# The last tile by token halves, and an earlier layer norm in the first tile

## The edit

The last tile leaves `stage_O`, `norm2`, `stage_F` and `norm3` for a new function, `last_end`. It runs projection O in two halves of 256 tokens and starts the norm of the first half within the second. The first five groups of the first MLP product are done together for each half, with the contraction index as the outer loop; three more groups of each half follow, and the other 24 at full width. Of the second MLP product six groups are at full width and two by halves. The eighth chunk's squares aren't added on GpSimd but enter the sum as a second matmul into the same PSUM bank. The final norm of a half sums into columns (tokens on the partitions), takes the root of 128x2 values and spreads them by a diagonal matrix and a matmul. In tile 0 the convolution's banks are given back in the first gate stage, and the layer norm's steps begin after group 2 instead of group 4 of the second gate stage.

```diff
-        dgb = [sb(f"dgb{i}", [128, 1, 128]) for i in range(NDGB)]; dgbB = bufs("dgb", NDGB)
+        dgb = [sb(f"dgb{i}", [128, 2, 128]) for i in range(NDGB)]; dgbB = bufs("dgb", NDGB)
...
+        def last_end(t):
+            b = t % 2
+            H = NT // 2
+            xHB, sHB, rHB = bufs("xh", NCH), bufs("sh", NCH), bufs("rh", 32)
+            accH = (accNB, Buf("accNh"))
+            xB = (xTB[b], xHB)
+            s_B = (sB, sHB)
+
...
+            def sq_last(j, hf):
+                c0 = hf * H
+                t_, tB_ = get_tmp("q")
+                S.op("act", lambda e: e.activation(out=t_[:, 0:H], in_=xv(j, c0, c0 + H), func=AF.Square), reads=[xB[hf][j]], writes=[tB_])
+                xtra[hf] = (t_, tB_)
+
+            def n2(hf):
+                ps, pB = get_ps(True)
+                c0 = hf * H
+                x_, xB_ = xtra[hf]
+                S.op("pe", lambda e: e.matmul(ps[:, 0:H], lhsT=oned[:, :], rhs=accN[:, c0:c0 + H], start=True, stop=False),
+                     reads=[onedB, accH[hf]], writes=[pB])
+                S.op("pe", lambda e: e.matmul(ps[:, 0:H], lhsT=oned[:, :], rhs=x_[:, 0:H], start=False, stop=True),
+                     reads=[onedB, xB_], writes=[pB])
+                S.op("act", lambda e: e.activation(out=ps[:, 0:H], in_=ps[:, 0:H], func=AF.Ln, bias=epst[:, 0:1], scale=1.0),
+                     reads=[pB, epsB], writes=[pB])
+                S.op("act", lambda e: e.activation(out=ps[:, 0:H], in_=ps[:, 0:H], func=AF.Exp, scale=-0.5), reads=[pB], writes=[pB])
+                yield
+                for j in range(NCH):
+                    t_, tB_ = get_tmp("n")
+                    S.op("dve", lambda e, j=j, t_=t_: e.tensor_tensor(out=t_[:, 0:H], in0=xv(j, c0, c0 + H), in1=ps[:, 0:H], op=ALU.mult),
+                         reads=[xB[hf][j], pB], writes=[tB_])
+                    S.op("act", lambda e, j=j, t_=t_: e.activation(out=s_t[:, j, c0:c0 + H], in_=t_[:, 0:H], func=AF.Identity,
+                                                                   bias=mcol(SH2, j), scale=mcol(SC2, j)),
+                         reads=[tB_, modB[SH2], modB[SC2]], writes=[s_B[hf][j]])
+                    if j in (1, 3, 5):
+                        yield
+                unhold(pB)
...
+            def n3(hf):
+                ps, pB = get_ps()
+                c0 = hf * H
+                x_, xB_ = xtra[hf]
+                for q in range(2):
+                    S.op("pe", lambda e, q=q: e.matmul(ps[:, q:q + 1], lhsT=accN[:, c0 + q * 128:c0 + (q + 1) * 128], rhs=oned[:, 0:1],
+                                                       start=True, stop=False), reads=[accH[hf], onedB], writes=[pB])
+                    S.op("pe", lambda e, q=q: e.matmul(ps[:, q:q + 1], lhsT=x_[:, q * 128:(q + 1) * 128], rhs=oned[:, 0:1],
+                                                       start=False, stop=True), reads=[xB_, onedB], writes=[pB])
+                st_, stB = get_stat()
+                S.op("act", lambda e: e.activation(out=st_[:, 0, 0:2], in_=ps[:, 0:2], func=AF.Sqrt, bias=epst[:, 0:1], scale=1.0),
+                     reads=[pB, epsB], writes=[stB])
+                S.op("dve", lambda e: e.reciprocal(out=st_[:, 1, 0:2], in_=st_[:, 0, 0:2]), reads=[stB], writes=[stB])
+                d, dB = make_diag(st_[:, 1, 0:2], stB, 128, 2)
+                yield
+                dg_live.discard(dgbB.index(dB))
+                pb, pbB = get_ps(True)
+                S.op("pe", lambda e: e.matmul(pb[:, 0:H], lhsT=ones[:, :], rhs=d[:, 0:2, :].rearrange("p q n -> p (q n)"), start=True, stop=True),
+                     reads=[onesB, dB], writes=[pbB])
+                for j in range(NCH):
+                    S.op("dve", lambda e, j=j: e.scalar_tensor_tensor(out=xv(j, c0, c0 + H), in0=xv(j, c0, c0 + H), scalar=vecs[:, FG, j:j + 1],
+                                                                      in1=pb[:, 0:H], op0=ALU.mult, op1=ALU.mult),
+                         reads=[xB[hf][j], vecB, pbB], writes=[xB[hf][j]])
+                    if j % 2 == 1:
+                        S.op("sp", lambda e, j=j: e.dma_start(
+                            out=yo[t].rearrange("p (c n) -> p c n", n=NT)[:, j - 1:j + 1, c0:c0 + H],
+                            in_=xT[b][:].rearrange("p (c n) -> p c n", n=NT)[:, j - 1:j + 1, c0:c0 + H]),
+                            reads=xB[hf][j - 1:j + 1], dma_key=("yh", hf, j), out_dma=True)
+                unhold(pbB)
...
+            o_blk = [use_block(("w", B_O + i), keep=True) for i in range(2)]
+            na, nb = n2(0), n2(1)
+            for hf in range(2):
+                c0 = hf * H
+                for j in range(NCH):
+                    slot, slB, _ = o_blk[j // 4]
+                    ps, pB = get_ps()
+                    mm(ps, pB, 0, H, [(wcol(slot, k, j % 4), [slB], pooled[:, k, c0:c0 + H], [plB[k]]) for k in range(NCH)])
+                    resid(j, ps, pB, G1, c0, c0 + H, [xTB[b][j]], [xB[hf][j]])
+                    if j < NCH - 1:
+                        sq(j == 0, j, c0, c0 + H, [xB[hf][j]], [accH[hf]])
+                    else:
+                        sq_last(j, hf)
+                    if hf == 1 and j in (1, 6):
+                        next(na)
+            for i in range(2):
+                release(o_blk[i][2])
+            for _ in na:
+                pass
+            f_blk = [use_block(("w", B_F1 + i), keep=True) for i in range(2)]
...
+            for hf in range(2):
+                c0, c1 = hf * H, (hf + 1) * H
+                six = [get_ps() for _ in range(5)]
+                for k in range(NCH):
+                    for j, (pf, pfB) in enumerate(six):
+                        slot, slB, _ = f_blk[j // 4]
+                        S.op("pe", lambda e, k=k, j=j, pf=pf, slot=slot, c0=c0, c1=c1: e.matmul(
+                            pf[:, 0:H], lhsT=wcol(slot, k, j % 4), rhs=s_t[:, k, c0:c1], start=(k == 0), stop=(k == NCH - 1)),
+                            reads=[slB, s_B[hf][k]], writes=[pfB])
+                    if hf == 0 and k == 2:
+                        next(nb)
+                for j, (pf, pfB) in enumerate(six):
+                    if hf == 0:
+                        S.op("dve", lambda e, pf=pf: e.tensor_scalar(out=pf[:, 0:H], in0=pf[:, 0:H], scalar1=0.0, scalar2=None, op0=ALU.max),
+                             reads=[pfB], writes=[pfB])
+                        S.op("act", lambda e, j=j, pf=pf, c0=c0, c1=c1: e.activation(out=r2f[:, j * 512 + c0:j * 512 + c1], in_=pf[:, 0:H], func=AF.Square),
+                             reads=[pfB], writes=r2B[j])
+                        next(nb, None)
+                    else:
+                        f1_evict(pf, pfB, j, c0, c1, [rHB[j]])
+                for j in range(5, 8):
+                    f1_group(f_blk[1][0], f_blk[1][1], j, c0, c1, [[s_B[hf][k]] for k in range(NCH)], r2B[j] if hf == 0 else [rHB[j]])
+            for i in range(2):
+                release(f_blk[i][2])
...
+            both = lambda k: r2B[k] + [rHB[k]]
+            for j in range(6):
+                slot, slB, _ = use_block(("w", B_F2 + j))
+                pw, pwB = f2_group(slot, slB, 0, NT, both, nohook)
+                resid(j, pw, pwB, G2, 0, NT, [xTB[b][j], xHB[j]], [xTB[b][j], xHB[j]])
+                sq(j == 0, j, 0, NT, [xTB[b][j], xHB[j]], list(accH))
+            st0, st0B = get_stat()
+            S.op("act", lambda e: e.activation(out=st0[:, 0, 0:1], in_=epst[:, 0:1], func=AF.Sqrt), reads=[epsB], writes=[st0B])
+            g_blk = [use_block(("w", B_F2 + j), keep=True) for j in (6, 7)]
+            ya, yb = n3(0), n3(1)
+            for hf in range(2):
+                for i in range(2):
+                    j = 6 + i
+
+                    def hook(k, hf=hf, i=i):
+                        if hf == 1 and k == (14, 16)[i]:
+                            next(ya, None)
+
+                    pw, pwB = f2_group(g_blk[i][0], g_blk[i][1], hf * H, (hf + 1) * H, both, hook)
+                    resid(j, pw, pwB, G2, hf * H, (hf + 1) * H, [xB[hf][j]], [xB[hf][j]])
+                    if i == 0:
+                        sq(False, j, hf * H, (hf + 1) * H, [xB[hf][j]], [accH[hf]])
+                    else:
+                        sq_last(j, hf)
+            next(yb)
+            next(yb, None)
...
-        stage_G(0, 0, hooks((0, cv(6)), (3, md(SH2, 0)), (3, cv(7)), (7, md(SH2, 1))), chains)
-        stage_G(0, 1, hooks((1, step(lns)), (2, s_pool), (3, step(lns)), (4, lambda: conv_banks(True)), (4, step(lnp)), *[(j, step(mg0)) for j in (2, 3, 4, 5)],
-                            (5, step(lnp)), (6, step(lnp)), (7, step(lnp)), (6, step(mg1)), (7, step(mg1))))
+        stage_G(0, 0, hooks((0, cv(6)), (3, md(SH2, 0)), (3, cv(7)), (4, lambda: conv_banks(True)), (7, md(SH2, 1))), chains)
+        stage_G(0, 1, hooks((1, step(lns)), (2, s_pool), (3, step(lns)), (2, step(lnp)), (3, step(lnp)), *[(j, step(mg0)) for j in (2, 3, 4, 5)],
```

(70 more changed lines are left out.)

## The program it belongs to

```python
h = (_rms(x) * (1.0 + sc1) + sh1).astype(dt)
a_val, a_gate, u, ga, gb = jnp.split(h @ w_in, ...)
a = a_val * jax.nn.sigmoid(a_gate)
conv = causal_depthwise_conv31(a) + conv_b
cn = layer_norm(conv) * ln_g + ln_b
o_a = jax.nn.silu(cn) @ w_conv_out
pooled = trailing_means(u) - u
o_b = ((pooled by groups @ pool_mix) * pool_scale) @ w_pool_out
m = jax.nn.sigmoid(ga) * o_a + jax.nn.sigmoid(gb) * o_b
x = x + g1 * (m @ w_out)
h2 = (_rms(x) * (1.0 + sc2) + sh2).astype(dt)
x = x + g2 * (jnp.square(jax.nn.relu(h2 @ w_ff1)) @ w_ff2)
y = _rms(x) * final_g
```

## The kernel as it stood

| | before |
|---|---|
| median of 3 runs | 1177.33 us (1174.63 to 1199.41) |
| the profiled execution | 1176.83 us |
| its span on the slowest core | 1174.9 us |
| spans of the 8 cores | 1162.3 to 1174.9 us |
| TensorE busy | 1072.5 us (91%) |
| VectorE, ScalarE, GpSimd busy | 61%, 46%, 35% |
| TensorE's share of the chain that ended last | 79% |

### Profiler output for the unedited kernel

The page is one execution under the profiler, slowest core; times in us unless marked ns, Lnnn a source line. Parts: engine busy times, 40 slices in busy tenths (PEclk is TensorE's granted clock), DMA queues, the critical chain, the costliest instruction groups (busy, mean ns, idle before and its releaser), DMA issues.

```text
span 1174.9 us, 24805 instructions; the slowest of 8 cores (1162.3 to 1174.9 us)
## 1 busy us (share of the span) xinstructions
PE 1072.5 (91%) x6258; PEld 504.3 (43%) x6258; DVE 716.3 (61%) x1142; ACT 542.0 (46%) x999; POOL 414.1 (35%) x392
## 2 busy tenths in 40 slices
PE   0599998979899999979999999999999999969995
PEld 0354554434355555434444444444444444424442
DVE  1321224355688887956599998765999997520012
ACT  3235893525456403554557214645573136256401
POOL 5125555243112225644212347443022275520011
PEclk9999999989899999999999999999999999979997
DMA  9999597599969999697788868675987545424421
GB/s 180 207 164 168 90 173 144 127 228 208 174 109 177 183 201 186 190 240 217 166 177 183 211 140 284 228 210 143 173 237 237 195 150 212 146 71 160 163 72 72
DMA packets 40684, 205.48 MB, mean 175 GB/s; under 512 B 4016, under 2 KB 4400, under 8 KB 26544
## 3 DMA queue, kind: packets, MB, share of 16 engines
q0 software_dynamic: 20160, 76.62, 42.1%
q1 hardware_dynamic: 20384, 127.28, 31.4%
HBM read 237.58 MB, written 45.34 MB: 241 GB/s over the span
## 4 chain that ended last, share of the span: by engine, by line
PE 79%; DMA 7%; ACT 4%; DVE 4%; issue 3%; POOL 2%; DVEq 0%; POOLq 0%; SPq 0%; ACTq 0%
PE ps L404 52%; PE ps L1161 19%; PE ps L756 5%; DMA ring<-wblk 4%; DMA xT<-xin 3%; PE ps L494 2%; DVE ps L818 1%; POOL dgp L744 1%; PE ps L761 1%; DMA yo<-xT 1%; ACT s_t L858 0%; DVE xT L715 0%; ACT L499 0%; POOL accN L468 0%; ACT s_t L688 0%
## 5 line engine op out<-in xcount | busy, mean ns | idle before, releaser
L818 DVE SCALAR_TENSOR_TENSOR ps<-aext,cw_sb,ps 128x512 f32<-128x512 bf16 x648 | 433.0, 745 | 1.7 <-PE ps L756 1.3
L404 PE MATMUL ps<-s_t,ring 128*128 128x512 bf16 x1280 | 297.6, 388 | 20.8 <-ACT s_t L858 9.1
L404 PE MATMUL ps<-h,ring 128*128 128x512 bf16 x1280 | 291.5, 384 | 9.0 <-DMA ring<-wblk 6.2
L1161 PE MATMUL ps<-r2f,ring 128*128 128x512 bf16 x1024 | 223.3, 379 | 0.0
L404 PEld LDWEIGHTS ps<-s_t,ring 128*128 128x128 bf16 x1280 | 124.4, 99 | 176.5 <-issue 44.4
L404 PEld LDWEIGHTS ps<-h,ring 128*128 128x128 bf16 x1280 | 123.7, 99 | 162.6 <-issue 27.9
L468 POOL TENSOR_TENSOR accN<-accN,tq 128x512 f32<-128x512 f32 x63 | 80.0, 1269 | 248.0 <-ACT tq L478 247.2
L1161 PEld LDWEIGHTS ps<-r2f,ring 128*128 128x128 bf16 x1024 | 99.7, 98 | 118.9
L344 POOL DMA_DIRECT2D ring<-wblk x72 | 53.0, 736 | 264.7 <-PE ps L404 197.1
L478 ACT ACTIVATE tq<-xT 128x512 f32<-128x512 f32 x63 | 39.0, 626 | 202.9 <-DVE xT L1165 177.1
L404 PE MATMUL ps<-pooled,ring 128*128 128x512 bf16 x512 | 116.6, 384 | 3.2 <-ACT ring L1041 1.8
(11 more groups left out here) (136 smaller groups left out, 954.2 us busy)
## 6 DMA issues: line engine op xcount, KB each, us to landing
ring<-wblk POOLq DMA_DIRECT2D x72, 1024.0 KB, 14.9
ring<-wscr SPq DMA_DIRECT2D x68, 1024.0 KB, 6.3
wscr<-ring SPq DMA_DIRECT2D x32, 1024.0 KB, 11.2
xT<-xin SPq DMA_DIRECT2D x8, 1024.0 KB, 10.9
yo<-xT SPq DMA_DIRECT2D x12, 512.0 KB, 3.7
yo<-xT SPq DMA_DIRECT2D x8, 256.0 KB, 2.2
ncs_old<-sconv SPq DMA_DIRECT2D x1, 1664.0 KB, 18.2
xT<-shist POOLq DMA_DIRECT2D x4, 272.0 KB, 32.2
```

What stands on the lines that cost most here:

```text
L404: S.op("pe", lambda e, l=l, r=r, i=i: e.matmul(ps[:, c0:c1], lhsT=l, rhs=r, start=(i == 0), stop=(i == n - 1)), reads=lB + rB, writes=[pB])
L818: S.op("dve", lambda e, j=j, k=k, ps=ps: e.scalar_tensor_tensor(out=ps[:, 0:NT], in0=aext[:, j, k:k + NT], scalar=cw[:, j, k:k + 1], in1=p ...
L1161: S.op("pe", lambda e, k=k, pw=pw, slot=slot: e.matmul(pw[:, 0:NT], lhsT=slot[:, k * 128:(k + 1) * 128], rhs=r2f[:, k * 512:(k + 1) * 512] ...
```

## On the chip

The edit saved 0.59% of the run time.

The ratio of the changed kernel to the kernel before is 0.9941 (95% interval 0.9924 to 0.9959), which is 6.9 us of 1175.63. The range of 1156 to 1170 us held the time, half a microsecond inside its upper edge; the forecast gain of 15.5 us was more than twice too large. One of the six runs on either side was in a slower state of the chip (1199.41 and 1340.22 us), and the ratio leaves it out.

The account below looks back on a forecast made before the run. The prediction took TensorE to bound the kernel. It summed 12 us at the norm, 4 at the end, less 1 for small matmuls, plus 0.5 in tile 0 to 15.5 us gained, so 1162 us, range 1156 to 1170 us.

Parts of the forecast that it names:

- The sign and the main mechanism: Last tile: kernel 1.3% faster, mainly because the first half's second RMS norm runs under the second half's projection.
- I leave 3.5 us of loss: Last tile, around the second norm: loss expected to remain, from the sums' own matmuls and a wait for the third chunk.
- 12 us gained at the norm: Last tile's second RMS norm: 12 us gained of about 15.4 us lost, with 3.5 us of loss left.
- The short wait: Last tile, first MLP product: TensorE waits briefly for the third normalised chunk, within the 3.5 us of loss left.
- the forecast's 15.4 us of loss before: Kernel before, last tile: about 15.4 us of TensorE time lost to the second RMS norm.
- I expect 11 us: Last tile, from the last matmul to the end: 11 us instead of 15 us.
- 4 us less 1: Last tile's end: 4 us gained, less 1 us for extra small matmuls in the stream.
- shorter multiplications: Last tile's end: the last eight multiplications, 5.36 us, become about 3.
- 1.4 us for the residual: Last tile's end: the first half's eight multiplications stand ahead of the last residual on VectorE, some 1.4 us.
- The extra small matmuls: Last tile: extra small matmuls in TensorE's stream cost 1 us.
- 0.5 us forecast: Tile 0, TensorE's 1.5 us wait for the layer norm's output: 0.5 us gained, since a 4.8 us weight-load wait may swallow it.
- unhidden weight loads: Rival, 384 half-width matmuls: each load adds about 0.1 us, 38 in all, so 1200 us; chance of slower 0.03.

## Afterwards

### Why the range held and the sum was twice too large

**The sign and the main mechanism were right.** With the last tile's new function alone the kernel's ratio to the one before was 0.9928 (0.9909 to 0.9947), with the earlier layer norm of tile 0 alone 1.0011 (1.0001 to 1.0022). The main cause of the measured gain is the last tile's second RMS norm running under the other half's matmuls: from the first matmul of the last O projection to the second MLP product the median core takes 78.12 instead of 84.05 us. With 1.4 us more in the second product and 1.9 us less at the end, that makes 6.4 us, and the whole kernel gained 6.9 us (0.9941, interval 0.9924 to 0.9959).

**That the range held was partly luck.** The forecast was counted from 1177.33 us, the first three runs of the kernel before; six runs gave 1175.63. The measured ratio applied to 1177.33 gives 1170.4 us, just outside the range.

**The step that failed: "I leave 3.5 us of loss" (the sums' own matmuls and a short wait for the third chunk), so 12 us gained at the norm.** It was 5.9. At the pace of the second product before (55.42 us for 256 matmuls) O and the first product need 69.3 us; 78.1 leaves 8.8 us of loss on the slowest core. The sums' matmuls take 1.75 of it, as the forecast had counted in. The short wait was for the first chunk, 1.15 us, and at half width the first O group also comes too early for the merged branches' last chunk (0.97 us, 0.23 before). What the prediction hadn't seen are the waits of 0.54, 0.98 and 0.98 us between the halves: the first five groups of a half, done together with the contraction index as the outer loop, hold five of the eight PSUM banks at once and finish together, and the second half's norm holds a sixth. So the second half's groups wait for the first half's evictions (the squared ReLU that empties a group's bank). These stand between normalisations on VectorE and ScalarE and come 1.25 us apart, while TensorE has only 24 matmuls (2.78 us) to do in the meantime. Behind these waits the granted clock fell from 1.00 to 0.50 (1.2 GHz) for a while on five of eight cores, which took another 1.4 us. The other 1.1 us weren't traced to a cause. Of the 6.1 us missing from the 12, the loss explains 5.3; most of the rest is that the forecast's 15.4 us of loss before were read on the one core whose clock stayed at 0.50 for 17.1 us (13.7 on the others), with a stretch of 85.2 us where the others took 83.8 to 84.2.

**That banks were the cause, and not slow chunks, is shown by the trace and two runs.** The matmuls that wait read the first chunk of the second half, which was ready by 1041.1 us, and start at 1042.78, 1044.03 and 1045.27, each 0.15 us behind a square that empties a bank. With the evictions moved ahead of the second half's norm that stretch took 76.0 or 77.7 us, because the fifth group then waited 1.7 us for the norm's own bank. With only four groups there besides, it was 74.9 us, with the chunks as late as before. A third run shows what the loop order cost: with the five groups in plain order, one after the other, and everything else in place, the stretch fell to 75.6 us on every core, although the first group then waits for its chunks, since the evictions then start behind the first group and not behind all five. The outer contraction, meant to help, cost 1.1 us on cores at full clock and 2.5 on the others. These are stretches of one profiled execution each; the whole times (ratios of 0.9937 in plain order and 0.994 with the evictions first) don't resolve 1 to 3 us.

Behind the three waits of at most 1 us, 37 half-width matmuls took 5.58 us at a granted clock of 0.74, and 4.20 us on a core where it stayed at 1.00. In plain order and with four groups, without these waits, no core's clock fell there. The Trainium skill, in "TensorE: Matmul & The Clock Gate", section "A second HAM failure mode: psum-queue depth-cycling", describes a kernel that idles briefly between matmul groups while it cycles through PSUM banks and so loses clock. The traces here agree, for a single fall and not on every core.

**The end: "I expect 11 us", it was 12.6; 4 us less 1, it was 1.9 less 1.4.** The items that the forecast names (15 us, less 2.4 for shorter multiplications and 1.3 for a GpSimd addition, plus 1.4 for the residual) add up to 12.8; for the other 1.8 us it gave no reason. The 1.4 us for the residual behind the first half's multiplications were sized right: the residual started 1.6 us after the last matmul, and when those multiplications were issued earlier, 0.1 us after it, with 10.5 us to the end. The mis-sized term is the chain from the residual to the second half's multiplications, for which 11 us leave about 4 (11 less 1.4, 3 and the 2.6 that the output takes after the last multiplication); it measured 5.25. The sums into columns take 1.4 us at a granted clock of 0.50, root, reciprocal and diagonal 1.1, and the spreading matmul 1.2: together no shorter than the old sum, logarithm and exponential (from 1163.35 to 1166.82 us, 3.5 us). The extra small matmuls cost 1.4 us in the second product, against 1 forecast: 0.81 for the first half's sums and 0.44 for spreading them.

**Tile 0: 0.5 us forecast, nothing measured.** The weight load behind the norm is still waited for (on the slowest core 4.8 us before, 4.4 after). And the earlier sums bring a wait of 2.9 us of their own: the sum's bank isn't free for a gate group until the norm's logarithm and exponential have read it, and the instruction ahead of that logarithm on ScalarE waits 3.4 us for VectorE. The prediction hadn't looked for that.

**The rival by which the kernel would have become slower, unhidden weight loads, was priced at 38 us and didn't come.** Forty half-width matmuls took 4.37 us, 0.109 each, half of the 0.216 of a full one; the second product, 128 of its matmuls at half width, is 1.40 us longer, of which 1.25 are the small matmuls named above.

**The chances** put 0.92 on within 2%, where the time came to lie.

### What to carry to other kernels

A loop order that lets TensorE use each chunk as it comes holds as many PSUM banks as it has groups open: before opening them, count the banks that the previous groups and the norm still hold, and put the evictions that free them ahead of other work on those engines. Here it took both: the evictions alone only moved the wait to the norm's bank, and with one open group fewer as well it went. When a second half reuses the first half's banks, the plain order with one open bank may be faster, even if it waits for the first chunks. Where work of an earlier part is to run under a later one, look at where it stands in its engine's order against the last item on the path: issuing eight multiplications 14 matmuls earlier shortened the end by 2.1 us.

### What the runs showed of the hardware

- A TensorE wait of a microsecond can cost more than itself: three of them, 2.5 us in all, came with 1.4 us of lower clock on five cores and none on three of the same execution. In plain order, without these waits, the clock stayed at 1.00 and all eight cores took the same 75.6 us.
- A multiplication of 128x256 took VectorE 0.40 us (3.22 for eight), one of 128x512 0.67 (5.36 for eight, before): halving the width saved 40%, not half.
- Sums into one column are not free: an fp32 pair with a single column took 0.36 us at a granted clock of 1.00 and 0.56 at 0.50 (1.2 GHz).
